# Mixer parts computed in transposed form, and the convolution moved to VectorE

## The edit

Queries, keys and the three inputs of the convolution are computed with the weights as the stationary operand, so that their columns stand on the partitions and the tokens along the free dimension. The norm's factor is then broadcast over the partitions by one pair of products and applied on VectorE, or in the score's scale. The convolution becomes six operations along the free dimension and some products on VectorE. Attention outputs come out transposed, with the probabilities scaled ahead of their transposition. Only the gating output is still transposed. The order of the units and the places of the copies, exponentials and transposes in each engine's program change too. In the first norm after a mixer, ScalarE's parts no longer wait for the output projection.

```diff
-ORDER = (0, 1, 8, 9, 4, 3, 6, 7, 2, 10, 5)
+ORDER = (0, 1, 8, 9, 4, 3, 2, 6, 7, 10, 5)
+ROW_UNITS = {4: 1, 5: 0, 6: 2, 9: 3}
+ROW_COUNT = {4: 2, 5: 4, 6: 6, 9: 8}
+Y_SOURCE = ((6, 0), (4, 2), (None, 4), (7, 6))
...
+            def y_hi_part(l, b):
+                bank, k = Y_SOURCE[b]
+                if bank is None:
+                    act.wait_ge(bg_read, l + 1)
+                    src = zc0[:]
+                else:
+                    act.wait_ge(yt_filled, 3 * l + (1, 2, 0, 3)[b])
+                    src = ps[:, bank, :].rearrange("p (k n) -> p k n", k=2)
+                nc.scalar.activation(yThi[:, k:k + 2, :], src, ACT.Copy).then_inc(yt_hi, 1)
+            def row_evict(l, m):
+                act.wait_ge(unit_used, U_IN[l] + m + 1)
+                act.wait_ge(rs_ready, 2 * l + 1)
+                c0 = ROW_UNITS[m] * W
+                for t in range(T):
+                    nc.scalar.activation(z[:, t, c0:c0 + W], ps[:, m % 2, t * W:(t + 1) * W],
+                                         ACT.Copy, scale=small[:, 6 + t:7 + t]).then_inc(z_ready, 1)
+            def columns_evict(l, m, dst, done):
+                act.wait_ge(unit_used, U_IN[l] + m + 1)
+                if l == m == 0:
+                    nc.scalar.activation(dst[:, 0, :], ps[:, 0, 0:TOK], ACT.Copy)
+                    nc.scalar.activation(dst[:, 1, :], ps[:, 2, 0:TOK], ACT.Copy).then_inc(done, 1)
+                else:
+                    nc.scalar.activation(dst, ps[:, m % 2, :].rearrange("p (c n) -> p c n", c=2), ACT.Copy).then_inc(done, 1)
+            def exponentials(l, a):
+                for t, sc in ((0, sc0), (1, sc1)):
+                    act.wait_ge(nm_ready, 4 * l + 2 * a + t + 1)
+                    for h in range(H):
+                        nc.scalar.activation(sc[:, a, h, :], sc[:, a, h, :], ACT.Exp, bias=negmax[:, a, t, h:h + 1],
+                                             accum_out=rowsum[:, a, t, h:h + 1]).then_inc(p_ready, 1)
+            def p_copies(l, a):
+                for j in range(3):
+                    act.wait_ge(pT_filled, 6 * l + 3 * a + j + 1)
+                    nc.scalar.activation(pT[:, j, :, :].rearrange("p h n -> p (h n)"), ps[:, 3 + j, :],
+                                         ACT.Copy).then_inc(pT_ready, 1)
             def mixer(l):
                 for i in range(3, 14):
                     if i < 13 and (l or i > 3):
                         split_w(U_IN[l] + i, KD * 256)
                     m = i - 3
...
+                    if m in (0, 2):
+                        columns_evict(l, m, qkT[:, m // 2, 0:2, :], q_ready)
+                    if m in ROW_UNITS:
+                        row_evict(l, m)
+                    if m == 7:
+                        columns_evict(l, m, zc0[:], cg_ready)
                     if l == 0 and i == 3:
                         split_w(U_IN[l] + i, KD * 256)
...
+                    if m == 4:
+                        exponentials(l, 0)
+                        act.wait_ge(sgT_filled, l + 1)
+                        nc.scalar.activation(sgw[:].rearrange("p g t -> p (g t)"), ps[:, 2, :], ACT.Copy).then_inc(sgT_ready, 1)
+                    if m == 5:
+                        exponentials(l, 1)
+                        act.wait_ge(z_ready, 8 * l + 4)
+                        nc.scalar.activation(z[:, :, 0:2 * W], z[:, :, 0:2 * W], ACT.Gelu_apprx_tanh).then_inc(gelu_done, 1)
+                    if m == 6:
                         act.wait_ge(ln_var, l + 1)
                         nc.scalar.activation(small[:, 10:12], small[:, 8:10], ACT.Sqrt).then_inc(ln_sd, 1)
...
+                    if m == 7:
+                        p_copies(l, 0)
+                    if m == 9:
+                        y_hi_part(l, 0)
+                        p_copies(l, 1)
+                y_hi_part(l, 1)
                 split_w(U_OUT[l] + 2, KD * 256)
-                for b in range(1, 4):
-                    hi_part(3 * l + 1, b)
+                y_hi_part(l, 2)
+                y_hi_part(l, 3)
...
+                if q in (0, 2):
+                    dve.wait_ge(rs_ready, q + 1)
+                    for t in range(T):
+                        nc.vector.tensor_scalar(dg[:, t, :], ident, small[:, 6 + t:7 + t], None, ALU.mult).then_inc(dg_ready, 1)
+                    link(nc.vector.tensor_scalar(small[:, 46:48], small[:, 6:8], float(DH) ** -0.5, None, ALU.mult))
...
+                def scale_p(a):
+                    for t, sc in ((0, sc0), (1, sc1)):
+                        dve.wait_ge(p_ready, 16 * l + 8 * a + 4 * (t + 1))
+                        link(nc.vector.reciprocal(rinv[:, a, t, :], rowsum[:, a, t, :]))
+                        wide = rinv[:, a, t, :].unsqueeze(2).to_broadcast([P, H, P * (t + 1)])
+                        nc.vector.tensor_tensor(sc[:, a, :, :], sc[:, a, :, :], wide, ALU.mult).then_inc(p_scaled, 1)
+                def keys(a):
+                    m = 2 * a + 1
+                    dve.wait_ge(unit_used, U_IN[l] + m + 1)
+                    nc.vector.tensor_tensor(qkT[:, a, 2:4, :], ps[:, m % 2, :].rearrange("p (c n) -> p c n", c=2),
+                                            rowR[:].unsqueeze(1).to_broadcast([P, 2, TOK]), ALU.mult).then_inc(k_ready, 1)
+                def convolution():
+                    dve.wait_ge(unit_used, U_IN[l] + 9)
+                    dve.wait_ge(cg_ready, l + 1)
+                    both = [P, 2, TOK]
+                    shifted = [cz[:, :, j:j + TOK] for j in range(3)]
+                    nc.vector.tensor_tensor(shifted[2], ps[:, 0, :].rearrange("p (c n) -> p c n", c=2), zc0[:],
+                                            ALU.mult).then_inc(xc_read, 1)
+                    dve.wait_ge(xc_read, l + 1)
+                    link(nc.vector.tensor_tensor(shifted[2], shifted[2], rowR2[:].unsqueeze(1).to_broadcast(both), ALU.mult))
+                    for c in range(2):
+                        link(nc.vector.tensor_scalar(cR[:, c, :], shifted[0][:, c, :], cw[:, c, 0:1], None, ALU.mult))
+                        for j in (1, 2):
+                            link(nc.vector.scalar_tensor_tensor(cR[:, c, :], shifted[j][:, c, :], cw[:, c, j:j + 1],
+                                                                cR[:, c, :], ALU.mult, ALU.add))
+                    link(nc.vector.tensor_tensor(cR[:], cR[:], rowR[:].unsqueeze(1).to_broadcast(both), ALU.mult))
+                def y_lo_part(b):
+                    bank, k = Y_SOURCE[b]
+                    dve.wait_ge(yt_hi, 4 * l + b + 1)
+                    src = zc0[:] if bank is None else ps[:, bank, :].rearrange("p (k n) -> p k n", k=2)
+                    nc.vector.tensor_tensor(yTlo[:, k:k + 2, :], src, yThi[:, k:k + 2, :].bitcast(f32),
+                                            ALU.subtract).then_inc(yt_lo, 1)
+                link(nc.vector.memset(cz[:, :, 0:2], 0.0))
                 for i in range(3, 13):
+                    if i == 4:
+                        dve.wait_ge(row_filled, l + 1)
+                        nc.vector.tensor_copy(rowR[:], ps[:, 3, 0:TOK]).then_inc(row_ready, 1)
+                        dve.wait_ge(row_ready, l + 1)
+                        link(nc.vector.tensor_tensor(rowR2[:], rowR[:], rowR[:], ALU.mult))
+                        keys(0)
+                    if i == 6:
+                        keys(1)
+                    if i == 8:
+                        scale_p(0)
+                    if i == 10:
+                        dve.wait_ge(ln_sd, l + 1)
+                        inverse_root(small[:, 8:10], small[:, 10:12], small[:, 14:16], small[:, 12:14], link)
+                        for t in range(T):
+                            link(nc.vector.tensor_scalar(v[:, t, :], v[:, t, :], stats[:, t, 6:7], small[:, 14 + t:15 + t],
+                                                         ALU.subtract, ALU.mult))
+                        nc.vector.tensor_tensor(v, v, lngb[:].unsqueeze(1).to_broadcast([P, T, W]), ALU.mult).then_inc(vn_ready, 1)
                     split(U_IN[l] + i, width=KD * 256)
                     if i == 4:
                         dve.wait_ge(sgw_in, 16 * (l + 1))
                         nc.vector.tensor_tensor(sgm[:], sgw[:], cst[:, C_CAUS:C_CAUS + P].unsqueeze(1).to_broadcast([P, H, P]),
                                                 ALU.mult).then_inc(sgw_masked, 1)
-                    if i == 5 and l == 0:
-                        dve.wait_ge(cst_in, 16)
+                    if i == 5:
+                        scores(0)
+                    if i == 7:
+                        scores(1)
+                    if i == 8 and l == 0:
                         nc.vector.tensor_copy(tri[:], cst[:, C_U:C_U + 2 * P].rearrange("p (j n) -> p j n", j=2)
                                               ).then_inc(tri_ready, 1)
                         tie = cst[:, C_TIE:C_TIE + NE * NE]
                         link(nc.vector.tensor_scalar(tie, tie, -2.0 ** -126, None, ALU.mult))
...
+                    if i == 9:
```

(162 more changed lines are left out.)

130 lines of the change are left out of this document (43 added, 87 removed).

## The computation

```python
def short_conv_mixer(z_c, conv_w):
    bg, cg, xc = jnp.split(z_c, 3, axis=-1)
    z = cg * xc
    zp = jnp.pad(z, ((0, 0), (CONV_WIDTH - 1, 0), (0, 0)))
    y = zp[:, 0:s] * conv_w[0]
    for tap in range(1, CONV_WIDTH):
        y = y + zp[:, tap:tap + s] * conv_w[tap]
    return bg * y
...
def hybrid_mixer(h, w_in, sgu_ln_g, sgu_w, sgu_b, conv_w, w_out):
    z = h @ w_in
    z_a, z_b, z_c, z_d = jnp.split(z, [cut1, cut2, cut3], axis=-1)
    qa, ka, va = heads(z_a)
    y_a = moba_attention(qa, ka, va)
    y_b = spatial_gating(z_b, sgu_ln_g, sgu_w, sgu_b)
    y_c = short_conv_mixer(z_c, conv_w)
    qd, kd, vd = heads(z_d)
    y_d = dilated_mixture_attention(qd, kd, vd)
    return jnp.concatenate([y_a, y_b, y_c, y_d], axis=-1) @ w_out
```

## Baseline

| | |
|---|---|
| median of 3 runs | 1251.19 us (1250.62 to 1251.79) |
| profiled execution | 1249.79 us |
| its span | 1248.0 us |
| TensorE busy | 1223.1 us (98%) |
| VectorE busy | 937.7 us (75%) |
| ScalarE busy | 789.5 us (63%) |
| chain that ended last | TensorE 91%, issue 4%, VectorE 3% |
| 15 to 100 us (first mixer) | TensorE 84.94, VectorE 52.03, ScalarE 55.61 us busy; granted clock 1.00 |
| 0 to 15 us | granted clock 0.79 |

### One profiled run, no edit

One profiled execution on the slowest core, in us unless ns is written; L12 is line 12 of the kernel. 1 busy time (PEld: TensorE's weight loads), 2 busy tenths in 40 slices (PEclk: granted clock), 3 DMA queues, 4 the chain that ended last, 5 costly groups with the idle time before them and its releaser, 6 DMA issues.

```text
span 1248.0 us, 17562 instructions
## 1 busy us (share of the span) xinstructions
PE 1223.1 (98%) x7133; PEld 1107.1 (89%) x7133; DVE 937.7 (75%) x691; ACT 789.5 (63%) x638; POOL 24.1 (2%) x14
## 2 busy tenths in 40 slices
PE   8999999999999999999999999999999999999996
PEld 7999999999999988888888888888888888888885
DVE  5656545444565678888888888888888988888885
ACT  5475434342556576776776777767677767676774
POOL 0000000000000000000000000000000000000000
PEclk8999999999999999999999999999999999999998
DMA  9644555555454769999999999999999999999991
GB/s 292 226 150 143 200 202 186 186 185 162 135 171 131 266 215 359 356 348 354 356 353 351 359 344 346 365 347 336 379 346 345 362 355 349 358 349 348 364 349 78
DMA packets 110752, 355.85 MB, mean 285 GB/s; under 512 B 6512, under 2 KB 66288, under 8 KB 102512
## 3 DMA queue, kind: packets, MB, share of 16 engines
q1 hardware_dynamic: 108992, 349.39, 77.8%
q0 software_dynamic: 1424, 5.24, 1.0%
q10 hardware_dynamic: 288, 0.52, 0.1%
HBM read 352.52 MB, written 2.62 MB: 285 GB/s over the span
## 4 chain that ended last, share of the span: by engine, by line
PE 91%; issue 4%; DVE 3%; ACT 1%; DMA 1%; DVEq 0%; SPq 0%; ACTq 0%
PE ps L1177 86%; PE ps L1532 2%; DVE act_b L1046 1%; DMA xs<-in_x_dram 1%; PE ps L1262 1%; DVE wlo L709 1%; ACT whi L396 1%; PE ps L1545 0%; PE ps L1433 0%; PE ps L1336 0%; PE ps L1304 0%; DVE where L1012 0%; ACT whi L403 0%; ACT hhi L556 0%; PE ps L1620 0%
## 5 line engine op out<-in xcount | busy, mean ns | idle before, releaser
L709 DVE TENSOR_TENSOR wlo<-raw,whi 128x2816 fp32r<-128x2816 f32 (+1 forms) x245 | 732.1, 2996 | 229.8 <-ACT whi L403 132.6
L396 ACT ACTIVATE whi<-raw 128x2816 fp32r<-128x2816 f32 x195 | 499.6, 2562 | 241.2 <-PE ps L1177 241.2
L1177 PE MATMUL ps<-whi,hThi 128*128 128x468 f32 (+2 forms) x1504 | 430.4, 342 | 2.6 <-DVE hTlo L760 1.7
L1177 PE MATMUL ps<-wlo,hThi 128*128 128x468 f32 (+2 forms) x1504 | 423.2, 337 | 0.0
L1177 PE MATMUL ps<-whi,hTlo 128*128 128x468 f32 (+2 forms) x1504 | 423.1, 337 | 0.0
L1177 PEld LDWEIGHTS ps<-whi,hThi 128*128 128x128 f32 x1504 | 281.7, 190 | 24.8 <-issue 3.4
L1177 PEld LDWEIGHTS ps<-wlo,hThi 128*128 128x128 f32 x1504 | 285.0, 190 | 19.4
L1177 PEld LDWEIGHTS ps<-whi,hTlo 128*128 128x128 f32 x1504 | 284.8, 189 | 19.2
L403 ACT ACTIVATE whi<-raw 128x2048 fp32r<-128x2048 f32 (+1 forms) x50 | 109.2, 2184 | 142.4 <-PE ps L1177 136.2
L1177 PE MATMUL ps<-whi,aThi 128*128 128x512 f32 (+1 forms) x492 | 148.5, 357 | 0.2 <-DVE wlo L709 0.2
L1177 PE MATMUL ps<-whi,aTlo 128*128 128x512 f32 (+1 forms) x492 | 145.2, 351 | 0.0
(11 more groups left out here) (192 smaller groups left out, 666.1 us busy)
## 6 DMA issues: line engine op xcount, KB each, us to landing
raw<-in_moe_w_gate_dram SPq DMA_DIRECT2D x64, 1408.0 KB, 8.1
raw<-in_moe_w_up_dram SPq DMA_DIRECT2D x64, 1408.0 KB, 8.2
raw<-in_moe_w_down_dram SPq DMA_DIRECT2D x64, 1408.0 KB, 8.4
raw<-in_w_in_dram SPq DMA_DIRECT2D x21, 1024.0 KB, 5.7
raw<-in_dense_w_gate_dram SPq DMA_DIRECT2D x8, 1408.0 KB, 6.2
raw<-in_dense_w_up_dram SPq DMA_DIRECT2D x8, 1408.0 KB, 6.1
raw<-in_dense_w_down_dram SPq DMA_DIRECT2D x8, 1408.0 KB, 6.4
raw<-in_w_out_dram SPq DMA_DIRECT2D x8, 1024.0 KB, 5.2
```

Of the source, the lines that this page charges most:

```text
L396: nc.scalar.activation(whi[:, s, :], slot, ACT.Copy).then_inc(hi_ready, 1)
L709: nc.vector.tensor_tensor(wlo[:, s, start:width], slot[:, start:width], whi[:, s, start:width].bitcast(f32), ALU.subtract).then_inc(lo_rea ...
L1177: return nc.tensor.matmul(out_ap, lhsT, rhs, start=start, stop=stop)
```

## Forecast, written ahead of the run

TensorE was taken to bound the kernel. New waits of 15 us less 5.7 saved make each mixer about 9 slower: 1251.2 + 18 (two mixers) - 1 (next norm) + 3 (clock) = 1271 us, range 1259 to 1281.

## Timing with the edit

Slower: a run takes 1.5% more time than it did.

| | before | after |
|---|---|---|
| median | 1250.9 us (4 runs) | 1269.37 us (1268.23 to 1269.94, 4 runs) |
| ratio to before | | 1.0147 (95% interval 1.0129 to 1.0164) |
| profiled execution, its span | 1249.79 us, 1248.0 us | 1269.94 us, 1268.2 us |
| TensorE busy | 1223.1 us | 1222.2 us |
| ScalarE busy | 789.5 us | 775.2 us |

A forecast was written before the change was run, and what follows sets the result against it.

The forecast's parts named there:

- its other way out: ScalarE's copies come in time through misjudged slack and the removed work shows in full: 1239 us; chance of faster 0.09.
- TensorE bounds the kernel, and what the mixers lose carries to the end: First mixer keeps TensorE busy nearly without a gap, the experts wait for it too; a mixer's loss or gain carries through.
- The removed work is worth about 5.7 us per mixer: Per mixer, 28 transposes (3.3 us) and the convolution's products (2.8 us) go, the factors' broadcast adds 0.4: 5.7 us gained.
- The first wait is about 10 us: After unit 7, TensorE waits for ScalarE's first three copies of transposed probabilities, reckoned to end about 10 us later.
- a floor of 4.3 us: Least first wait per mixer: split, eviction and copies on ScalarE behind unit 7, 1.9 + 0.6 + 1.8 us.
- ScalarE arriving late: From unit 4's end ScalarE has splits, evictions, exponentials (10.5 us) and more, so its copies end about 10 us after unit 7.
- The second wait is 5.2 us: Unit 10 waits for ScalarE's second three copies, behind unit 9's split and eviction: 1.9 + 0.9 + 0.6 + 1.8 us per mixer.
- The clock costs 3 us: In a 10 us pause of TensorE, longer than any here, the granted clock may fall; 3 us added in all.
- About 1 us is won because the next norm's parts no longer wait for the output projection: In the norm after a mixer, parts freed from waiting for the output projection take about 1 us off the total.
- the 30 forecast: New waits of TensorE for ScalarE's copies over both mixers, forecast as 15 us per mixer.
- the floors alone: Summed instruction times behind units 7 and 9 in each mixer: at least 4.3 us and 5.2 us of wait.

## Review

### Why the prediction was right, and where its terms were off

The prediction was 1271 us, with 1259 to 1281; the kernel took 1269.37 us. The main cause is the one it named: **two places in ScalarE's fixed program, where the copies of the transposed probabilities stand behind work that needs a later unit of TensorE, make TensorE wait 5.8 and 4.7 us in each mixer, 21.1 us in all.** With the first attention's products one unit later and the second three copies one unit earlier, and nothing else changed, the kernel took 1238.8 us instead of 1269.4. The first edit alone gave 1252.6 us, the second alone 1256.3 us. That the new form itself costs more than it saves is excluded by the kernel with both edits: it is 11.7 us faster than the one before the change (1238.8 against 1250.5 us). It also stands where the prediction put its other way out, 1239 us if the copies come in time; in the changed kernel they do not.

Term by term, the profiled spans (1268.2 - 1248.0 = 20.2 us) come to 21.1 (waits) + 8.4 (slow clock behind them) + 2.6 (dense part) - 12.05 (work removed) = 20.05 us. The 8.4 is what the two mixers lose against the kernel with both edits beyond the waits, so this sum closes by construction. The check on it is a kernel with idle products in the waits: its span is 11.1 us shorter, against 8.4 + 2.6.

- *TensorE bounds the kernel, and what the mixers lose carries to the end.* Right: from the last mixer's end to the program's end it is 832.0 us before and 832.2 us after.
- *The removed work is worth about 5.7 us per mixer.* With both waits edited away the stretch from the start to the first transposes behind the first mixer takes 6.1 us less than before the change (104.64 against 110.75 us), and the second mixer 5.9 us less (89.25 against 95.19). The sum was near, one part of it was missed. The attention's products were taken to cost the same; 24 records of them take 1.80 us where they took 2.79, though the moving operand of each grew from 64 to 128 columns. What shrank is the stationary operand: 64 columns of values instead of 128 of probabilities.

  ```profile
  94.78 2.79 PE L1177 MATMUL ps<-z,pT 128*128 128x64 f32 x24
  ```

  The Trainium skill (TensorE: Matmul & The Clock Gate, "LDWEIGHTS (loading the stationary operand)") says that the time of a load goes with its columns. The trace agrees in direction: the records start about every 0.11 us before and every 0.07 us after, so not quite half. No run varied the operands alone. New waits of 0.3 and 0.4 us for VectorE around the output projection took part of this back.
- *The first wait is about 10 us.* It was 5.8. This step was mis-sized: a floor of 4.3 us for what stands between unit 7 and the copies' end, and the rest for ScalarE arriving late. The lateness was added up from the mean times of single instructions, 457 + 202 ns for an exponential and the reading of its sum, 10.5 us for sixteen. In the trace after, a group of eight takes 3.6 us (51.34 to 54.96), as each instruction starts before the record of the one ahead has ended, so sixteen are 7.2 us. The Trainium skill (ScalarE: Activation LUTs, "What ACT_TABLE_LOAD costs") states that activations back to back overlap by about 93 ns; the trace shows it, with an exponential of 0.40 us at 51.34 and the next record, the reading of its sum, at 51.65. By these numbers 3.3 of the 4.2 us too many come from there, which is an estimate, as no run changed the exponentials. What was left of the lateness is 1.9 us: ScalarE was free when unit 7 ended (67.67 us), but its next instruction, a square root, waited 1.84 us for statistics from VectorE. The floor came out a little under its 4.3 us: split, eviction and copies took from 69.62 to 73.46 us, 3.8 us.
- *The second wait is 5.2 us.* It was 4.7: 1.91 (split), 0.82 (eviction), 0.59 and 1.58, less their overlaps. Right.
- *The clock costs 3 us.* Too little. In the first mixer the whole loss against the kernel with both waits edited away is 119.02 - 104.64 = 14.4 us, of which 10.6 are waits and 3.8 the rest, nearly all of it slow products (the attention's took 1.5 us more, those of the unit behind the second wait some 2 us more); in the second 15.1, 10.5 and 4.6: together 8.4 us. Of the 48 products of the unit behind the second wait, the first 21 started every 0.21 us and the rest every 0.12 us. With idle products in the pauses the granted clock stayed at 1.00 there and the time fell to 1259.7 us, by 9.7 us, some 2.6 us of it in the dense part.
- *About 1 us is won because the next norm's parts no longer wait for the output projection.* This missed: at the start of the dense part TensorE waits 1.45 us for VectorE before and after alike. What it waits for there is the first of VectorE's four rest parts (125.58 us before, 133.85 us after), which stands in VectorE's program behind the last residual sum and six small operations on indices. ScalarE's parts, which the change lets start earlier, are not what holds it: from the first transposes of the feed-forward's input to that product it is 15.67 us in either kernel.
- *Not foreseen:* the dense part takes 2.6 us more. Some 1.6 us of it come from a slow clock at its start; the other 1.0 us is spread over what follows, at a granted clock of 1.00, with its cause open.

The errors are on both sides: the waits were 9 us less than the 30 forecast, the clock and the dense part cost some 8 us more than allowed for. The direction rests on the floors alone, 4.3 + 5.2 us against 5.7 per mixer, which already were a loss; how large it is came out near by compensation.

That a wait of this kind costs twice, once as a pause and once as a clock, is also what the Trainium skill describes (TensorE: Matmul & The Clock Gate, "HAM oscillation — how this bites in real kernels"): a kernel whose products pause for data between groups starts each group at the lower clock. The rows here agree for both pauses: the granted clock is 0.50 over the 3.5 us behind the one of 5.8 us, and 0.70 over the 7.9 us behind the one of 4.7 us.

### What to carry to other kernels

When each engine runs a fixed list, a copy that another engine waits for must stand ahead of the first instruction in its list that needs that engine's next piece of work; check for every cross-engine wait what the producer has to finish first, and by what that in turn is held. A rewrite that moves a consumer ahead must move its producer too: here TensorE's first attention moved from behind unit 9 to behind unit 7, while ScalarE's copies for it stayed behind the eviction of unit 7. The arithmetic was worth 11.7 us of gain and two misplaced calls turned that into 18.5 us of loss. Price a pause of TensorE of several us with the slow products behind it: 10.6 us of pauses cost 14.4 in one mixer.

### What the runs showed of the hardware that was not expected

The clock also fell where no new pause is. At the start of the dense part TensorE idles 0.35 and then 1.45 us before and after alike. In the kernel before, the 3.3 us behind that have a granted clock of 1.00; after the change they have 0.61 (first line before, then after):

```profile
126.40:129.70 3.30, 3.28 (x21) 3.30 (x22) 2.55 (x9) 1.33 (x2) 0.00 (x0) 1.00 1.04 367
134.70:138.00 3.30, 3.30 (x13) 3.30 (x14) 2.52 (x9) 1.36 (x2) 0.00 (x0) 0.61 1.03 374
```

The changed kernel with only one of its two waits per mixer taken away shows 0.64 and 0.65 there; with both taken away, and so with no long pause ahead, 0.57; with idle products put into both waits it shows 1.00, like the kernel before. The dense part takes 2.6 us more than before in the changed kernel (212.66 against 210.06 us) and 1.6 us more without the waits. VectorE's parts of the weight splits mark the progress. Counted from the first transposes of the feed-forward's input, the third behind them starts at 20.30 us in all three kernels, the fourth at 26.22 us before, 27.87 us after the change and 27.79 us without the waits; so the slow clock costs 1.6 us. Most of the other 1.0 us of the changed kernel lies in the next eight weights: they take 61.9 us (146.89 to 208.76 us) and not 61.0 (136.97 to 197.99 us), with 386 products in each and a granted clock of 1.00, and no run explains that. So the same short gaps cost 1.6 us or nothing, depending on something else. It may be the moment at which the stretch comes: the Trainium skill (TensorE: Matmul & The Clock Gate, "What's actually happening") says that the chip watches TensorE's activity on a count of its own, which the start of a kernel does not reset. Each of these is one profiled execution and no run here varied the moment alone, so that is left open. It also means that 0.1 to 0.2% between two versions of this kernel may come from there and not from their edits.

The changed kernel has one more such stretch, in the second layer before the experts: a granted clock of 0.50 from 453.00 to 456.30 us, where the kernel before has 1.00 at the same place in its work (433.00 to 436.30 us). There the low clock cost next to nothing, as TensorE would have waited anyway: it idled 1.1 us from 433.00 to 440.00 us before and 0.2 us from 453.00 to 460.00 us after, and the parts from the last mixer on took 832.0 and 832.2 us.
